# Constant table in two loads, key evacuation ahead of a rotation, scores between keys and values, an index rotation at slot 5

### What is the reference?

```python
def adaln_terms(c, ada_w, ada_b): ...          # shift, scale, gate from the condition

def odd_mixer(xl, xc, need_ctx, w_in, q_norm_w, wq_b, kv_norm_w, wkv_b, w_out):
    cq_l, ckv_l, kr_l, z_l = jnp.split(xl @ w_in, ODD_SPLITS, axis=-1)
    ...
    qn_l, qr_l = queries(cq_l, seq)
    q_l = jnp.concatenate([qn_l, apply_rope(qr_l, cos, sin)], axis=-1)
    k_l, v_l = keys_values(ckv_l, kr_l_rot, seq)      # rms_norm(ckv) @ wkv_b, then split
    ...
    o_l = sweep_query_blocks(lambda qb: mla_core(qb, k_all, v_all), q_l)
    out_l = (o_l.reshape(bsz, seq, C_WIDTH) * jax.nn.silu(z_l)) @ w_out

def hybrid_layer(x, gain, w_in, f_bias, w_branch, w_out):
    h = rms_norm_2(x, gain)
    ...                                               # q, k, v, gate of three branches, index heads
    oa = moba_attention(rope_partial(qa), rope_partial(ka), va) * jax.nn.silu(ga)
    qi = rope_partial(q_idx.reshape(B, S, IDX_HEADS, IDX_DIM), pos)
    ki = rope_partial(k_idx[:, :, None, :], pos)[:, :, 0, :]
    ob = dsa_attention(rope_partial(qb), rope_partial(kb_), vb_, qi, ki, wi) * jax.nn.silu(gb)
    oc = forgetting_attention(qc, kc, vc, log_f) * jax.nn.silu(gc)
    y = jnp.einsum('nbsw,nwd->bsnd', jnp.stack([oa, ob, oc]), w_branch)
    return x + jnp.einsum('bsd,de->bse', jnp.sum(gates * y, axis=2), w_out)
```

### What does the change do?

The constant table is loaded in two parts: columns 0 to 512 (`K_PRC`) at chunk 7 as before, the other 1,024 columns (0.5 MB) at chunk 28, counted by a semaphore of their own, which VectorE awaits ahead of the second block and TensorE ahead of the decay sums. In the latent attention, VectorE evacuates the keys of the second `wkv` chunk ahead of the slot's evacuation, in which a rotation lies, and TensorE makes the scores of pair 0 between the keys and the values of the first `wkv` chunk. In the second block, in both layers, the rotation of index queries 0 and 1 moves from slot 11 to slot 5 of VectorE's program, and the reciprocals of a head pair stand ahead of the rotation, the scores and the splits of their slot.

```diff
@@ -270,7 +270,7 @@
 TURN_SLOT = {s + 3 + e: 2 * n + e for s, n in DUO_SLOT.items() for e in range(2)}
 VALUE_SLOT = {17: 0, 24: 1, 32: 2, 40: 3, 48: 4, 54: 5}
 IDX_SLOT = {12: 0, 15: 1, 19: 2, 23: 3}
-KI_SLOT, QI_SLOT = 4, {11: 0, 13: 1}
+KI_SLOT, QI_SLOT = 4, {5: 0, 13: 1}
 TOPK_SLOTS = (26, 28, 30, 31, 32, 37, 38, 39)
 FEW_SLOT, LOG_SLOT, ROWS_SLOT, DECAY_SLOT = 9, 16, 17, 23
 NORM_SLOT = {1: (0, 1), 2: (2, 3, 4), 3: (5, 6, 7)}
@@ -536,6 +536,7 @@
         vec_in, ident_in, const_in, ws_in, ln_in, lam_in, misc_in, stored = (
             sem("vec_in"), sem("ident_in"), sem("const_in"), sem("ws_in"), sem("ln_in"), sem("lam_in"),
             sem("misc_in"), sem("stored"))
+        rows_in = sem("rows_in")
         ones_set, eps_set, lam_set = sem("ones_set"), sem("eps_set"), sem("lam_set")
         lam_exp = sem("lam_exp")
         cond_t, cond_set, cond_zero = sem("cond_t"), sem("cond_set"), sem("cond_zero")
@@ -773,6 +774,9 @@
                 load_raw(r)
             for r in range(HELD, RB + LAYERS_2 * C2):
                 load_raw(r)
+                if r == L0_IN:
+                    for a, b in ((K_PRC, K_ID), (K_ID + P, K_END)):
+                        sp.dma_start(const[:, a:b], t["consts"][:, a:b]).then_inc(rows_in, 16)
                 if r == RB + GAIN_SLOT:
                     sp.wait_ge(og_set, LAYERS_2 * NTRIP)
                     sp.dma_start(last_gain, t["final_gain_2"][0:D].rearrange("(a d) -> a d", a=1).broadcast_to([P, D]))\
@@ -781,8 +785,7 @@
                     for n in ada_pair(ADA_OF_SLOT[r - 2]):
                         load_ada(n)
                 if r == 7:
-                    for a, b in ((0, K_ID), (K_ID + P, K_END)):
-                        sp.dma_start(const[:, a:b], t["consts"][:, a:b]).then_inc(const_in, 16)
+                    sp.dma_start(const[:, 0:K_PRC], t["consts"][:, 0:K_PRC]).then_inc(const_in, 16)
                     for j, name in enumerate(("b_lq1", "b_lk1", "b_lq2", "b_lk2")):
                         sp.dma_start(lamt[:, j, :], t[name].broadcast_to([P, B_HEAD_DIM])).then_inc(lam_in, 16)
                     for lay in range(LAYERS_2):
@@ -1612,7 +1615,7 @@
                     after(nc.vector.tensor_tensor(neg_lam, small[:, 35:36], small[:, 34:35], ALU.subtract))
                     after(nc.vector.tensor_scalar(neg_lam, neg_lam, LAM_INIT, None, ALU.subtract))
                     after(nc.vector.tensor_scalar(subln, vec[:, V_SUBLN:V_SUBLN + 1], 0.5 * (1.0 - LAM_INIT), None, ALU.mult))
-                    dve.wait_ge(const_in, 32)
+                    dve.wait_ge(const_in, 16)
                 for i in L0_SPLITS.get(s, []):
                     product_lo(i)
                 for h in HEAD_END.get(s, ()):
@@ -1774,7 +1777,7 @@
                     dve.wait_ge(m_hi_set, 8 + p + 1)
                     nc.vector.tensor_tensor(mix_o[1][:, heads, q], prod_o[:, :, q], mix_o[0][:, heads, q].bitcast(F32),
                                             ALU.subtract).then_inc(m_lo_set, 1)
-                if 1 <= s <= L1_IN:
+                if 1 <= s <= L1_IN and s != WKV_SLOT[1]:
                     l1_evacuate(s - 1)
                 if s == LAT_SLOT:
                     latent_rsqrt(kv_stat, kv_sums, C_KV_RANK, 2)
@@ -1788,6 +1791,7 @@
                 if s == WKV_SLOT[1]:
                     for i in range(4, C_HEADS):
                         keys_evacuate(i)
+                    l1_evacuate(s - 1)
                 p = L1_PAIR.get(s - 2)
                 if p is not None:
                     heads, q = slice(p // 2 * 2, p // 2 * 2 + 2), slice(P * (p % 2), P * (p % 2) + P)
@@ -1828,6 +1832,7 @@
 
 
             two_norms_rsqrt(2, 2)
+            dve.wait_ge(rows_in, 32)
 
 
             tile_cols = ((0, 128), (128, 384))
@@ -1946,6 +1951,9 @@
                         dve.wait_ge(misc_set, 2 * lay + 2)
                         after(nc.vector.tensor_tensor(ki_h, ki_h, sc[:, 0, factor], ALU.mult))
                         rotate(ki_h, ki_h, pr_cos, pr_sin, PR_SHUFFLE)
+                    if s - 1 in PAIR_SLOT:
+                        head_reciprocal(2 * PAIR_SLOT[s - 1])
+                        head_reciprocal(2 * PAIR_SLOT[s - 1] + 1)
                     if s in QI_SLOT:
                         i = 2 * QI_SLOT[s]
                         dve.wait_ge(*freed_at(G2_OF[("qi", i + 1)], lay))
@@ -1973,9 +1981,6 @@
                         head_scores(2 * t)
                         head_scores(2 * t + 1)
                         split_lo(pos(s, lay) + AHEAD)
-                    if s - 1 in PAIR_SLOT:
-                        head_reciprocal(2 * PAIR_SLOT[s - 1])
-                        head_reciprocal(2 * PAIR_SLOT[s - 1] + 1)
                     if 1 <= s <= B2_IN:
                         h_evacuate(s - 1)
                     if 5 <= s <= B2_IN and t is None:
@@ -2115,7 +2120,7 @@
                     return [(wh[:, k, a], wl[:, k, a], cqn_hi[:, k, :], cqn_lo[:, k, :]) for k in range(kt)], SEQ
                 return [(wh[:, k, :], wl[:, k, :], h_hi[:, k, EARLY[lay]], h_lo[:, k, EARLY[lay]]) for k in range(kt)], SEQ
 
-            def project(c, lay=None, part=(0.0, 1.0), moving=None, order=range(KT)):
+            def project(c, lay=None, part=(0.0, 1.0), moving=None, order=range(KT), only=None):
 
 
 
@@ -2124,6 +2129,8 @@
                 if part[0] == 0:
                     pe.wait_ge(lo_done, pos(c, lay) + 1)
                 for kind, i, _ in chunk_groups(*chunks[c]):
+                    if only not in (None, kind):
+                        continue
                     g = of[(kind, i)]
                     terms, n = chunk_terms(kind, i, c, lay)
                     kt = len(terms)
@@ -2463,7 +2470,7 @@
                     project(C0 + L1_IN + m, part=(a / KT, b / KT), moving=(m_lo_set, lambda k: 8 + k // 2 * 2 + 2))
 
             for s in range(L1_IN):
-                if s in L1_PAIR:
+                if s in L1_PAIR and L1_PAIR[s]:
                     l1_scores(L1_PAIR[s])
                 if s - 1 in L1_PAIR:
                     l1_turn(L1_PAIR[s - 1])
@@ -2504,7 +2511,12 @@
                     elif s >= 2:
                         if name in ("wq", "wkv"):
                             pe.wait_ge(*freed_at(G1_OF[("cq", 1) if name == "wq" else ("ckv", 0)], None))
-                        project(C0 + s, moving=ready)
+                        if s == WKV_SLOT[0]:
+                            project(C0 + s, only="kn")
+                            l1_scores(0)
+                            project(C0 + s, only="vm")
+                        else:
+                            project(C0 + s, moving=ready)
                         if s == LAT_SLOT + 1:
                             keys_spread(sc[:, 0, :])
                 if s == CQ_STAT:
@@ -2639,6 +2651,8 @@
                         last.then_inc(tr_done, 1)
                     if s == DECAY_SLOT:
                         bank_t = turn2_bank(TR2_OF[("cf", 0)], 3)
+                        if lay == 0:
+                            pe.wait_ge(rows_in, 32)
                         pe.wait_ge(lf_set, lay + 1)
                         nc.tensor.matmul(bank_t[0:N_DECAY, 0:SEQ], lf_rows[:, 0, :], cum[:, 0:SEQ], start=True, stop=False)
                         nc.tensor.matmul(bank_t[0:N_DECAY, P:SEQ], lf_rows[:, 1, :], cum[:, 0:P], start=False, stop=True)\
```

### Where does the old version spend its time?

One profiled execution on the slowest core, in us unless ns is written; L12 is line 12 of the kernel. 1 busy time (PEld: TensorE's weight loads), 2 busy tenths in 40 slices (PEclk: granted clock), 3 DMA queues, 4 the chain that ended last, 5 costly groups with the idle time before them and its releaser, 6 DMA issues.

```text
span 1057.7 us, 17811 instructions
## 1 busy us (share of the span) xinstructions
PE 1035.2 (98%) x6745; PEld 881.0 (83%) x6745; DVE 733.4 (69%) x1569; ACT 591.5 (56%) x1188; POOL 2.6 (0%) x10
## 2 busy tenths in 40 slices
PE   5999999999999999999999999999999999999997
PEld 3777777788996779989898988889989898888886
DVE  4635466786687767798689775658787688765565
ACT  4523245554365556558767774445578667655444
POOL 0000000000000000000000000000000000000000
PEclk9999999999999999999999999999999999999999
DMA  9898661223342225555455556666455456555662
GB/s 324 274 327 266 184 215 52 60 60 99 84 117 80 71 60 145 140 163 148 129 154 151 156 161 197 186 192 180 137 157 153 133 142 164 158 173 173 188 216 81
DMA packets 203548, 165.38 MB, mean 156 GB/s; under 512 B 7100, under 2 KB 172712, under 8 KB 203464
## 3 DMA queue, kind: packets, MB, share of 16 engines
q1 hardware_dynamic: 202944, 163.28, 52.7%
q0 software_dynamic: 192, 0.66, 0.2%
q10 hardware_dynamic: 328, 0.32, 0.1%
HBM read 163.18 MB, written 1.05 MB: 155 GB/s over the span
## 4 chain that ended last, share of the span: by engine, by line
PE 88%; DVE 6%; ACT 2%; issue 2%; DMA 1%; SPq 1%; ACTq 0%; DVEq 0%
PE pj L2084 23%; PE pj L2086 22%; PE pj L2085 22%; DVE w_lo L1338 2%; PE tr L2651 2%; PE ac L2446 1%; PE pj L2179 1%; PE tr L2312 1%; PE ac L2589 1%; PE sc L2432 1%; PE sc L2300 1%; PE ac L2326 1%; ACT w_hi L836 1%; DMA ada_raw<-in_ada_w_dram 1%; PE sc L2435 1%
## 5 line engine op out<-in xcount | busy, mean ns | idle before, releaser
L1338 DVE TENSOR_TENSOR w_lo<-raw,w_hi 128x1024 fp32r<-128x1024 f32 (+2 forms) x258 | 309.4, 1202 | 155.4 <-ACT w_hi L836 154.2
L836 ACT ACTIVATE w_hi<-raw 128x1024 fp32r<-128x1024 f32 (+2 forms) x258 | 267.6, 1040 | 97.3 <-PE pj L2086 90.1
L2084 PE MATMUL pj<-h_hi,w_hi 128*128 128x256 f32 (+1 forms) x960 | 297.8, 310 | 0.5 <-DVE m_lo L1744 0.2
L2086 PE MATMUL pj<-h_hi,w_lo 128*128 128x256 f32 (+1 forms) x960 | 291.2, 303 | 0.0
L2085 PE MATMUL pj<-h_lo,w_hi 128*128 128x256 f32 (+1 forms) x960 | 291.0, 303 | 0.0
L2084 PEld LDWEIGHTS pj<-h_hi,w_hi 128*128 128x128 f32 x960 | 183.6, 191 | 16.6 <-issue 8.1
L2086 PEld LDWEIGHTS pj<-h_hi,w_lo 128*128 128x128 f32 x960 | 183.7, 191 | 7.3
L2085 PEld LDWEIGHTS pj<-h_lo,w_hi 128*128 128x128 f32 x960 | 183.9, 192 | 6.2
L2084 PE MATMUL pj<-w_hi,h_hi 128*128 128x512 f32 x344 | 137.4, 399 | 0.4 <-DVE h_lo L1412 0.4
L2086 PE MATMUL pj<-w_hi,h_lo 128*128 128x512 f32 x344 | 134.2, 390 | 0.0
L2085 PE MATMUL pj<-w_lo,h_hi 128*128 128x512 f32 x344 | 134.1, 390 | 0.0
(11 more groups left out here) (376 smaller groups left out, 1480.9 us busy)
## 6 DMA issues: line engine op xcount, KB each, us to landing
raw<-in_w_in_dram SPq DMA_DIRECT2D x152, 512.0 KB, 3.8
ada_raw<-in_ada_w_dram SPq DMA_DIRECT2D x48, 512.0 KB, 8.7
raw<-in_even_w_in_dram SPq DMA_DIRECT2D x28, 512.0 KB, 7.9
raw<-in_w_branch_dram SPq DMA_DIRECT2D x24, 512.0 KB, 3.6
raw<-in_w_out_dram SPq DMA_DIRECT2D x16, 512.0 KB, 4.2
raw<-in_odd_w_in_dram SPq DMA_DIRECT2D x11, 512.0 KB, 4.0
raw<-in_even_w_out_dram SPq DMA_DIRECT2D x8, 512.0 KB, 3.9
raw<-in_odd_w_out_dram SPq DMA_DIRECT2D x8, 512.0 KB, 3.9
```

The source lines that it names most:

```text
L836: last = nc.scalar.activation(hi, src, ACT.Copy)
L1338: last = nc.vector.tensor_tensor(lo, src, hi.bitcast(F32), ALU.subtract)
L2084: nc.tensor.matmul(dst, lh, rh, start=first, stop=False)
L2086: return nc.tensor.matmul(dst, ll, rh, start=False, stop=final)
```

### What were the times without the change?

| what | value |
|---|---|
| median of 3 runs | 1059.17 us |
| the profiled execution, its own time | 1059.68 us |
| its span in the profile | 1057.7 us |
| TensorE matmul busy | 1035.2 us, 98% |
| VectorE busy | 733.4 us, 69% |
| ScalarE busy | 591.5 us, 56% |
| share of TensorE in the chain that ended last | 88% |
| granted TensorE clock | 0.996 of full |
| DMA from 48 to 66 us | 281 GB/s, engines 94% busy |
| TensorE busy from 332 to 350 us | 17.0 us |
| VectorE busy from 447 to 472 us | 23.65 us |
| transposes of the second block's softmax (L2651) waiting | 0.6 us, 2 times |

### What happened to the run time?

The kernel needs nearly the same time, 0.35% more.

The changed kernel takes 1062.49 us (median of 7 runs, 1061.36 to 1064.89) against 1059.11 us (7 runs, 1058.11 to 1060.13) for the kernel before beside it: a ratio of 1.0035, 95% interval 1.0024 to 1.0047, slower by 3.4 us. The profiled execution took 1061.43 us, with a span of 1059.5 us and a granted clock of 0.998.

What follows compares the result with a forecast made beforehand. The prediction took TensorE to set the time, busy for 1035.2 of 1057.7 us. Its terms summed as 1059.2 - 1.5 + 1.0 + 5.2 - 0.6 = 1063.3; it forecast 1063.2 us, range 1059.6 to 1064.8.

Steps and rivals of the forecast that it cites:

- VectorE is full at slot 5: Second block, each layer: the 2.7 us rotation ahead of slot 5's weight splits makes slots 7 and 8 wait, +5.2 us.
- The reciprocals come earlier: Second block, slots 11 and 13: reciprocals 2.7 us earlier close a 0.3 us wait in each layer, -0.6 us.
- The scores ahead of the values: Latent attention: pair 0's exponential moves 1.6 us later, so pair 1's scores start 1.6 us later; +1.0 together with the keys.
- the keys give back 0.55: Latent attention: keys ahead of the rotation close a 0.55 us wait; +1.0 us together with the scores.
- The load of the adaLN weights: First block: 0.5 MB of constants leaves the queue ahead of this load, 1.9 us, closing a 1.5 us wait: -1.5.
- the last two terms: Latent attention's scores and keys, forecast +1.0 us together, and the first block's adaLN weight load, forecast -1.5 us.
- the three small terms: Reciprocals in the second block (-0.6 us), scores and keys in the latent attention (+1.0), adaLN load in the first block (-1.5).
- splits with hidden slack: Second block, strongest way to not slower: rotation costs TensorE nothing, kernel about 1057 us; chances faster 0.11, same 0.17.

### Why was the prediction right?

The forecast was 1063.2 us and slower, in a range of 1059.6 to 1064.8 (its terms add up to 1063.3); the kernel took 1062.49, against 1059.11 for the kernel before. The main cause of the measured outcome is the rotation of two index queries at slot 5 of the second block, 2.7 us of VectorE's work put where VectorE had none to spare. With that rotation alone put back to slot 11 the kernel took 1056.86 us where the kernel before took 1058.51 (ratio 0.9989, interval 0.9979 to 0.9998). With that rotation alone moved, in the kernel before, it took 1064.0 (ratio 1.0056, interval 1.0041 to 1.0071). TensorE's waits for weight splits were 0.3 us in the first and 5.4 in the second.

*VectorE is full at slot 5, so slots 7 and 8 wait 2.6 us in each layer, +5.2.* Right, and a little too small. The changed kernel waited 1.79 and 0.71 us there, and slot 8 began 2.92 us later when counted from slot 5, +5.8 in two layers. Most of the 0.42 us that the two waits leave is the drain of the matmul ahead of each, which the idle time does not count: such matmuls are 0.28 us long and start 0.12 us apart, so 0.16 us at each wait. The reading that carried it: in the kernel before, the split for slot 8 ended 0.07 us before TensorE began that slot, and from the shuffle that ends at 454.08 us up to that split, which starts at 456.05, VectorE's pieces followed one another without a wait:

```profile
454.11 0.69 DVE L1431 TENSOR_TENSOR rope<-rope,const 128x512 f32<-128x512 f32 x1
454.72 0.69 DVE L1432 TENSOR_TENSOR terms<-terms,const 128x512 f32<-128x512 f32 x1
455.44 0.69 DVE L1433 TENSOR_TENSOR work<-rope,terms 128x512 f32<-128x512 f32 x1
```

The share of busy time (VectorE 69% over the span) says nothing of this.

*It does not matter where in slot 5 the rotation stands.* This was implied, not said. With the split ahead of the rotation slot 7 waited 0 and slot 8 waited 2.76 us: the wait only moved. The time did not stay, though, but rose to 1066.97 us, in part since the granted clock fell behind that one longer wait, 1.6 us in each layer.

*The reciprocals come earlier and close a wait of 0.3 us in each layer, -0.6.* Right, and too small; with only the rotation put back the stretch from slot 8 to slot 8 of the next layer was 0.52 us shorter than in the kernel before, and from there to the end 0.47, so -1.0 in two layers.

*The scores ahead of the values push pair 0's exponential back by 1.6 us, the keys give back 0.55, +1.0 together.* The mechanism was right, since ScalarE takes its work in the order of its program: the first maximum was there at 331.12 us, and the exponential that needed it began at 335.48, behind four value evacuations and three weight pieces. The Trainium skill (TensorE: Matmul & The Clock Gate, the table at its head) calls the queues of ScalarE and VectorE strict first-in first-out; the trace agrees, with those 4.4 us. The wait for the exponential rose from 0.45 to 1.92 us, and the stretch around it from 19.53 to 20.16: +0.6. With the scores alone put back it was 18.65, so the scores cost 1.5 and the keys give 0.9; the keys were mis-sized, at the bare wait. In the profiles of the two experiments that kept the scores ahead of the values (the rotation put back; the split exchanged with the rotation) the same stretch took 21.8 and 21.9 us, with a granted clock of 0.72 for 6 us behind the wait of 1.92 us: there the latent part costs 2.3 us more than before, not 1.0. What the scores cost the whole kernel stays open. With them alone put back it took 1061.16 us (ratio 1.0026, interval 1.0016 to 1.0035, where the changed kernel has 1.0035 and 1.0024 to 1.0047), and a slow stretch of the clock at 430 to 435 us took the 1.5 us back. Of the six profiles the three with the scores behind the values have that stretch, and the three others lack it; whether the order brings it about is not shown.

*The load of the adaLN weights comes 1.9 us earlier and its wait closes, -1.5.* The sign was right; the wait closed in one of four profiles. In that of the changed kernel both waits went, and the stretch was 1.94 us shorter (1.86 us instead of 3.80). In the three other profiles with the early load a wait of 0.64 to 0.89 us was left, and the stretch took 2.71 to 3.24 us. With the rotation alone moved, and so without the early load, it took 3.40. So the load gives at most 1.9 us and in some executions next to nothing; no run put it back alone.

The terms as read from one pair of profiles, 5.8 - 1.0 + 0.6 - 1.9 = 3.5, come close to the 3.4 us between the medians, but that is luck in part: the two profiled executions differ by 1.75 us, the slow stretch at 430 to 435 us is not among the terms, and the last two terms came out otherwise in other profiles. A firmer check of the three small terms is their sum, forecast at -1.1: the kernel with the rotation alone put back has all three, and took 1.65 us less than the kernel before between the medians (1.2 by the ratio, its interval 0.2 to 2.2). So the rotation was foreseen with its mechanism and nearly its size, and the rest as a sum.

The way to the other side that the prediction named, splits with hidden slack, is refuted by the runs with the rotation alone: there was none. Its price of about 1057 us also left out the 1.6 us that the scores were said to cost.

### What carries over to other kernels?

Before work is moved on an engine that is not the bottleneck, look at the stretch it moves into, not at the engine's share: find the next thing that the bottleneck takes from it, and how long before its use that is done. Where the answer is 0.07 us and the pieces ahead of it have no gaps, the whole length of the moved piece comes out as a wait, as it did here on either side of the first split. When work is reordered on one engine, follow the fixed order of the others too: counted from the keys, the scores came 2.7 us earlier here, and their exponential 1.6 us later.

### What did the runs show of the hardware?

A wait of TensorE could cost more than its length. After one wait of 2.76 us in the second block (the split ahead of the rotation, both layers) matmuls of 512 columns, which had started 0.23 us apart, started 0.43 us apart from 460.34 to 462.90 us, the granted clock of the stretch was 0.79, and 1.6 us more were lost in each layer. After one wait of 1.92 us in the latent attention the clock stayed at 1.00 in the changed kernel and fell to 0.72 over 6 us in the two other profiles that had this wait. After a wait of 1.8 us at slot 7, with 3.1 us of matmuls up to a second wait of 0.71 us, it stayed at 1.00 in both layers of the changed kernel and of the rotation alone. With the scores put back it stayed so in the first layer, and fell in the second: matmuls of 256 columns, 0.12 us apart before the wait, then started 0.21 us apart, and the second wait did not come.

```profile
767.02 0.39 PE L2089 MATMUL pj<-h_hi,w_hi 128*128 128x256 f32 x1 [1.81 <-DVE w_lo L1341]
...
768.01 0.41 PE L2091 MATMUL pj<-h_hi,w_lo 128*128 128x256 f32 x1
768.23 0.41 PE L2089 MATMUL pj<-h_hi,w_hi 128*128 128x256 f32 x1
```

A long wait was not needed for it either. In the kernel before, the clock of 0.69 from 430 to 435 us followed a wait of 0.25 us and sixteen matmuls of one column, and three of the six profiles have such a stretch there:

```profile
430.00:435.00 5.00, 5.00 (x32) 4.98 (x31) 3.42 (x15) 0.84 (x3) 0.00 (x0) 0.69 0.03 9
```

So the same wait went either way, and no run here shows what decides it. The two levels are 2.4 and 1.2 GHz. The Trainium skill (TensorE: Matmul & The Clock Gate, "What's actually happening") has the array's clock gated between the half and the full rate by how busy TensorE has been; on the two rates the trace agrees, with 0.43 against 0.23 us from start to start.

Of the changed kernel's seven executions the two slowest, 1064.31 and 1064.89 us, had a mean clock of 0.993, the two fastest, 1061.36 and 1061.43, one of 0.998. With the scores put back time and clock did not go together so: 1059.82 and 1062.68 us both had 0.998.
